# Decoder block on eight cores: bf16 copies of the MLP weights made in DRAM ahead of the MLP

**Trace summary.** How to read it: one execution, slowest core, us unless ns; L and a number is a source line. 1 busy time by engine, 2 the same in 40 slices (tenths; PEclk the granted TensorE clock), 3 DMA queues, 4 the chain that set the end, 5 groups by cost and what they waited for, 6 DMA issues and landing times.

```text
span 2321.4 us, 42771 instructions; the slowest of 8 cores (2308.3 to 2321.4 us)
## 1 busy us (share of the span) xinstructions
PE 2223.5 (96%) x13388; PEld 1285.6 (55%) x13388; DVE 1424.7 (61%) x2006; ACT 1052.2 (45%) x1871; POOL 876.0 (38%) x938
## 2 busy tenths in 40 slices
PE   4989999999998999999999999989999999999998
PEld 3555555555554888876666666634444444444443
DVE  4654255776767788874444554676666666556564
ACT  2652354655553333344444444467788771111111
POOL 0011297756532577753333333310000122445443
PEclk9999999999999999999999999999999999999999
DMA  9988446478856624185444442773323796444442
GB/s 260 249 237 240 150 150 189 126 179 214 214 155 167 212 81 128 52 244 188 150 150 151 150 141 106 175 175 127 128 90 113 166 167 209 181 182 169 176 163 109
DMA packets 125635, 383.79 MB, mean 165 GB/s; under 512 B 10596, under 2 KB 69092, under 8 KB 105960
## 3 DMA queue, kind: packets, MB, share of 16 engines
q1 hardware_dynamic: 101736, 302.41, 39.4%
q0 software_dynamic: 21952, 75.51, 15.8%
q10 hardware_dynamic: 1728, 3.15, 0.5%
HBM read 284.55 MB, written 138.41 MB: 182 GB/s over the span
## 4 chain that ended last, share of the span: by engine, by line
PE 85%; DMA 7%; DVE 3%; issue 3%; ACT 1%; POOL 1%; SPq 1%; DVEq 0%; ACTq 0%; POOLq 0%
PE ps L506 18%; PE ps L617 17%; PE ps L591 13%; PE ps L378 13%; PE ps L248 6%; PE ps L519 5%; PE ps L553 4%; DMA big<-x 3%; PE ps L526 2%; PE ps L445 1%; DMA big<-wmix 1%; DMA fd<-big 1%; DMA big<-wsd 1%; PE ps L404 1%; PE ps L419 1%
## 5 line engine op out<-in xcount | busy, mean ns | idle before, releaser
L506 PE MATMUL ps<-big 128*128 128x256 bf16 x4144 | 463.4, 273 | 6.4 <-DVE big L1108 4.6
L506 PEld LDWEIGHTS ps<-big 128*128 128x128 bf16 x4144 | 403.5, 98 | 66.4 <-issue 12.2
L591 PE MATMUL ps<-big 128*128 128x512 bf16 x1792 | 393.1, 381 | 18.2 <-DVE big L1511 7.8
L617 PE MATMUL ps<-big 128*128 128x512 bf16 x1792 | 387.3, 379 | 2.7 <-ACT big L707 1.7
L378 PE MATMUL ps<-big 128*128 128x512 bf16 x1536 | 363.9, 382 | 0.0
L591 PEld LDWEIGHTS ps<-big 128*128 128x128 bf16 x1792 | 175.2, 98 | 234.9 <-issue 29.3
L617 PEld LDWEIGHTS ps<-big 128*128 128x128 bf16 x1792 | 175.2, 98 | 214.6 <-issue 3.7
L378 PEld LDWEIGHTS ps<-big 128*128 128x128 bf16 x1536 | 143.9, 99 | 146.7 <-issue 6.3
L1306 DVE TENSOR_TENSOR big<-ps,big 128x384 f32<-128x384 f32 (+1 forms) x192 | 121.3, 632 | 139.7 <-PE ps L406 139.5
L248 PE MATMUL ps<-big 128*128 128x512 bf16 x768 | 173.7, 383 | 10.8 <-DVE big L1266 6.2
L841 ACT ACTIVATE big<-big 128x384 bf16<-128x384 f32 (+1 forms) x192 | 111.9, 584 | 142.4 <-DVE big L1306 142.4
(11 more groups left out here) (179 smaller groups left out, 3350.9 us busy)
## 6 DMA issues: line engine op xcount, KB each, us to landing
big<-x SPq DMA_DIRECT2D x64, 512.0 KB, 6.8
fd<-big SPq DMA_DIRECT2D x128, 256.0 KB, 3.1
big<-fd SPq DMA_DIRECT2D x32, 1024.0 KB, 7.3
big<-hsd SPq DMA_DIRECT2D x15, 1792.0 KB, 10.1
big<-w_ada SPq DMA_DIRECT2D x24, 1024.0 KB, 9.0
wsd<-big POOLq DMA_DIRECT2D x20, 1024.0 KB, 9.9
big<-wsd SPq DMA_DIRECT2D x20, 896.0 KB, 10.8
x1s<-big SPq DMA_DIRECT2D x32, 512.0 KB, 2.6
```

The source lines that it names most:

```text
L506: mm = E.matmul(self.psf(b)[:, s * 256:(s + 1) * 256], lhsT=self.ws[tiles[s]][:, wi, k, :], rhs=h[:, hi, k, :], start=first and s == 0 and ...
L591: mm = E.matmul(self.psf(b), lhsT=self.w1t[q][:, wi, k, c * 128:(c + 1) * 128], rhs=h[hi][:, k, :], start=first and k == 0, stop=k == 3, s ...
L617: mm = E.matmul(self.psf(b), lhsT=rows[:, j, :], rhs=self.w2t[q][:, c, wi, :], start=first and j == 0, stop=j == 15, skip_group_check=True)
```

**Timings so far.**

| | before |
|---|---|
| timed runs, us | 2319.74 and 2589.34 (median 2454.54) |
| the profiled execution's own time, us | 2323.03 |
| its span on the slowest core, us | 2321.4 |
| spans of all cores, us | 2308.3 to 2321.4 |
| granted TensorE clock, by core | 0.992 to 0.996 |
| TensorE busy | 2223.5 us, 96% |
| VectorE, ScalarE, GpSimd busy | 61%, 45%, 38% |
| HBM read, written | 284.55 MB, 138.41 MB |

**Computes.**

```python
def reference(x, c, w_ada, ..., w_out, g_norm_mlp, w_mlp_in, w_mlp_out, g_norm_final):
    ...
        # token mixing: dilated attention and short convolution, gated and merged
        merged = jax.nn.sigmoid(g_a + ba) * y_attn + jax.nn.sigmoid(g_b + bb) * y_conv
        x = x + gate1 * (merged @ w_out[l])

        # channel mixer: squared-ReLU MLP
        h2 = rmsnorm(x, g_norm_mlp[l]) * (1.0 + scale2) + shift2
        x = x + gate2 * (jnp.square(jax.nn.relu(h2 @ w_mlp_in[l])) @ w_mlp_out[l])
    return rmsnorm(x, g_norm_final)
```

**Change tried.** 24 transfers are added on the GpSimd queue, from DRAM to DRAM, that read f32 weights and write bf16 copies (`w1b`, `w2b`). The eight of `w1` are issued in quads 2, 7, ..., 37, the sixteen of `w2` in the steps `t` from 1 to 7. The loads of `w1t` and `w2t` keep their places, numbers and waits, but read the bf16 copies; the first of each kind also waits until all copies of its matrix are written.

```diff
+                                ('w1b', [8, 128, 4096], BF16), ('w2b', [16, 128, 2, 1024], BF16)):
...
             if q in (9, 13, 17, 21):
                 self.pool_wb(E, (q - 9) // 4)
+            if q % 5 == 2:
+                self.pool_w1_cast(E, q // 5)
...
                 self.pool_gate(E, t, f)
+                if t and f in (1, 5) or t == 6 and f in (3, 7):
+                    self.pool_w2_cast(E, 2 * t - 2 + f // 4 if f % 4 == 1 else 14 + f // 4)
...
+        if q == 0:
+            E.wait_ge(self.sem('w1c'), 128)
         E.dma_start(out=self.w1t[q][:, 0:4].rearrange('p q k n -> p (q k n)'),
-                    in_=self.io['w1'][:, p:p + n].rearrange('p j q k n -> p (j q k n)')).then_inc(self.sem('vstw1w2_%d' % q), 16)
+                    in_=self.io['w1b'][q]).then_inc(self.sem('vstw1w2_%d' % q), 16)
+
+    def pool_w1_cast(self, E, q):
+
+        p, n, _ = self.wtile[q]
+        E.dma_start(out=self.io['w1b'][q], in_=self.io['w1'][:, p:p + n].rearrange('p j q k n -> p (j q k n)')
+                    ).then_inc(self.sem('w1c'), 16)
+
+    def pool_w2_cast(self, E, i):
+
+        q, h = divmod(i, 2)
+        j = self.wtile[q][0]
+        E.dma_start(out=self.io['w2b'][i], in_=self.io['w2'][:, j:j + 2, 2 * h:2 * h + 2, :].rearrange('p j a n -> p j (a n)')
+                    ).then_inc(self.sem('w2c'), 16)
...
-        E.dma_start(out=self.w2t[q][:, :, at, :], in_=self.io['w2'][:, j:j + n, at, :]).then_inc(done, 16)
+        if q == 0 and at == 0:
+            E.wait_ge(self.sem('w2c'), 256)
+        h, a = divmod(at, 2)
+        E.dma_start(out=self.w2t[q][:, :, at, :], in_=self.io['w2b'][2 * q + h][:, :, 512 * a:512 * a + 512]).then_inc(done, 16)
```

More of the change, by code:

```diff
@@ L71, in dram @@
                                 ('hsd', [8, 128, 7, 4, 256], BF16), ('wsd', [20, 128, 8, 4, 128], BF16), ('yd', [8, 128, 8, 512], BF16),
-                                ('vd', [N_HEADS, 128, 32, 128], BF16), ('od', [4, 128, S], BF16)):
+                                ('vd', [N_HEADS, 128, 32, 128], BF16), ('od', [4, 128, S], BF16),
+                                ('w1b', [8, 128, 4096], BF16), ('w2b', [16, 128, 2, 1024], BF16)):
             io[name] = nc.dram_tensor(name, list(shape), dt, kind='Internal').ap()
```

**Estimate beforehand.** The prediction took TensorE to set the time, its matmuls filling 96% of the span, so only its idle time could be won. From 2321 us it took 5 off and added 1, about 2317 us, range 2306 to 2331.

**After the run.** The edit cost 0.66% of the run time.

The changed kernel took 2338.03 us (median), the kernel before on the same chip 2323.95 us. The ratio is 1.0066, 95% interval 1.0056 to 1.0076: 15 us slower, where 2317 us and a small gain were forecast. (The median of 2454.54 us shown for before mixes one run at full clock and one at a lower clock; all ratios here compare undisturbed runs.)

A forecast was written before the change was run, and what follows sets the result against it.

The forecast's parts named there:

- The step that failed: Mixing stage: copies cost about 82 us of all engines over 500 us, some 0.16 more share; charged 1 us.
- Loads are issued tens of us ahead and land in 5 to 10 us: Mixing stage: loads there have time to spare; L506 waits only 6.4 us in all, mostly for VectorE.
- The price of a copy: Mixing stage: 16.8 MB written by the casting queue at 206 GB/s, about 82 us of all engines.
- The way to slower that the prediction named: Mixing stage: slow DRAM-to-DRAM casts each delay hsd, yd, x transfers 1 to 2 us beyond slack; 2345 us; chance 0.04.
- The gain: MLP's opening: long fd store lands some 8 us sooner, TensorE wins 4 to 6 of its 7.5 us wait.

**Why the forecast of a small gain was wrong.**

The main cause of the measured loss is one transfer in one place. The last of the eight w1 copies was issued at 1000.7 us, into the reload of the weight and activation tiles with which the first of the eight steps of the mixing stage begins. The 16 DMA engines were 90 to 105% busy from 1000 to 1050 us before the change (10 us windows of core 3, which can read a little above 100%), and the last loads landed just in time: TensorE waited 1.0 us for the load of od, the attention's output, on core 3. With the copy it waited 9.6 us for od and 4.7 us for yd, the convolution's output, there. The kernel before with that single copy added took 2343.91 us against 2323.9 us (ratio 1.0082, 19 us); with all 24 copies, but the w1 copies closer together so that the last one was issued 40 us earlier, it took 2315.94 us.

- The step that failed: the copies' cost was averaged and put at 1 us, and it was some 19 us for one of them. The prediction took 82 us of engine work over a stage of 500 us, added 0.16 to a share of 0.3 to 0.7, and saw room. A mean share says how much room a stage has, not when. The page's own slices had the answer: the eighteenth DMA digit, 986 to 1044 us, is an 8 after a 1, and the page has TensorE waiting for yd, if only 0.6 us. Over the 60 us from the burst's load of hsd the engines were busy 53 to 57 us, by core, so 3 to 7 us were free, and a copy takes about 7 us. A wait for a load, however short, means that this load has no slack left. The reverse doesn't hold: four of the cores had no wait for a load there before, and waited 16 us for loads in the changed kernel all the same.
- The stage itself was misplaced: the 42 groups of projections that open it, the quads, were taken to run from 1000 to 1260 us, and they ran to about 1030 us. The copies were issued in every fifth. With the right times the five-quad spacing would have put the last copy on the busiest slice of the stage.
- "Loads are issued tens of us ahead and land in 5 to 10 us" held for the median and not for this burst: on core 3 before, the od loads took 5.4 to 10.7 us (the longest in this burst) and the hsd loads 7.3 to 28.9 us. The yd and od loads of the first step are issued behind eight others of the burst, and od about 10 us before TensorE needed it (core 3, before the change).
- The price of a copy was low by some 30%: 206 GB/s gave 82 us for all of them, measured 115 us. That alone was harmless: outside the burst 24 copies cost nothing measurable (0.9999 of before, 0.9989 to 1.0009, with the copies made and not read).
- The way to slower that the prediction named had the right mechanism, transfers held beyond their slack, but spread it over 24 copies at 1 to 2 us each and had a chance of 0.04 for it with the kernel near 2345 us. It was one copy, with some 15 us of waits.
- The gain was right in mechanism, and its size came out partly by luck. It was forecast at 5 us, through an earlier landing of the fd stores at the MLP's opening. With the loads alone switched from f32 to bf16 the kernel went from 2323.34 to 2315.94 us, 6.3 us by the ratios; the longest store of fd took 6.7 to 9.1 us, by core, instead of 17.1 to 22.7 us, which is more than the 8 us forecast, but the wait for ScalarE fell only from a mean of 5.8 to 2.2 us, by 3.6 us. The clock may give most of the rest, which the forecast left out: over 1500 to 1640 us it was granted at 0.96 to 0.99 with the f32 loads and at 0.99 to 1.00 with the bf16 ones, and the MLP's matmuls from 1480 to 1700 us took 381 to 386 ns against 379 to 381 ns. 3 ns in the mean over some 830 of them is an estimated 2.5 us.
- What the stall cost beyond its own length: on core 3 the granted clock was 1.00 up to 1020 us, 0.83 in the 10 us in which TensorE first waited, for hsd, and 0.79 and 0.53 from 1040 to 1060 us, where it stood idle for yd and od and then started again. 0.5 is its lower level, 1.2 GHz. The 512 matmuls on yd (L520) took 123.5 us instead of 120.9 us on the same core, the 256 on od 66.6 instead of 65.7 us, and the projections (L507) 465.2 instead of 463.4 us: about 5 us more. This agrees with the Trainium skill, "TensorE: Matmul & The Clock Gate", Part 1, by which an idle array drops to 1.2 GHz and must be busy again to regain 2.4 GHz.

The copy came from GpSimd and the loads from SyncE. The Trainium skill, "DMA: Bandwidth & Descriptors", section "Issuing engines are not separate DMA queues", says that transfers from either run on the same 16 engines and interleave. The trace agrees: with the copy in flight the engines were at a share of 0.99, and 4.3 MB instead of 6.2 MB arrived in the first 20 us of the burst.

What stays open is why a copy that takes about 7 us of the engines by itself, of which 3 to 7 us were free, delays the last loads by some 15 us. A lower rate of the engines is at most a part of it. With the casting copy 215 GB/s arrived in the first 20 us on core 3, against 312 GB/s, but these count the bytes written, and the copy reads twice of what it writes. With a plain bf16 copy in the same place it was 251 to 312 GB/s by core, against 280 to 312 GB/s before, and the kernel was still 0.69% slower. Whether the read from DRAM, the write to it or the order in which an engine serves its queues does it, no run here separates.

**What to carry to other kernels.**

Before adding background traffic, look for the fullest DMA slice of the stage and for any wait of the bottleneck engine on a load, down to half a microsecond: there the slack is gone, and one megabyte can cost more than all the rest. A core without such a wait may have as little slack, so the full slice counts by itself. Place such transfers by the times of the trace, not by an even step of a loop counter. Here the stretch before the burst, where the engines were 0.3 busy, took eight copies of 1 MB, issued from 766 to 962 us over all cores, at no measurable cost, and one issued some 40 us later, at the burst's start, cost 19 us.

**What the runs showed of the hardware that was not expected.**

- A DRAM-to-DRAM transfer of 1 MB from GpSimd is slow and heavy: from f32 to bf16 it took 11.6 to 16.6 us to land (medians of eight on each core of the changed kernel), about 7 us of all 16 engines, and 16.4 to 20.8 us in the burst. A plain bf16 one took 8.7 to 15.2 us there and made the kernel 0.69% slower, against 0.82%.
- Loads of the same 1 MB of bf16 into SBUF landed in 6.2 to 8.2 us from bf16 and in 10.1 to 13.9 us from f32 (medians of eight on each core, in the kernels before and changed and in the two with the w1 copies closer together).
